# Norms by logarithm and exponential, state decay on ScalarE, two alternating filling banks and a new scan order in a streaming encoder layer

## What was changed

- **Norms.** The square goes to VectorE (`squares_of`, two heads ahead). `lengths` takes the logarithm of the sum plus eps and then, in a second instruction with a scale of -0.5, the exponential; VectorE's reciprocals (norms and `on`) go. In the scan the last products of `on` are a step of their own, `og`.
- **State.** S becomes two buffers; the decay is a step `dec` of ScalarE (four copies of 128 columns with a scale) from one into the other; the sum of chunk 0 is a copy; `ks` of chunk 0 and the state product of `go` 0 go, and `vn` 0 reads the scaled values.
- **Fillings.** Even and odd tiles use banks 6 and 5 for their 512 columns and bank 7 for the other 128; five banks are left for the rounds. The plan of steps changes: norms 10 instead of 32, cumulative sums 2 (4), chunk products 27 (32), sel rounds 24 (12), xtr 3 (4), levels 30 (12), scan 16 (16).
- **Scan order** as in the diff; `vtok` and `mkT` become rounds that ScalarE copies.
- **Mix.** The gate half of tile 0 is loaded and split during the attention and multiplied first; pieces are spread up to unit 33.
- Some semaphores are merged, and `ms_rows` lies elsewhere.

```diff
@@ -106,10 +106,11 @@

-SCAN = (("ks", 0), ("vn", 0), ("go", 0), ("ds", 0), ("ks", 1), ("kst", 0), ("on", 0), ("vn", 1), ("ks", 4),
-        ("go", 1), ("ds", 1), ("vn", 4), ("ks", 2), ("on", 1), ("go", 4), ("vn", 2), ("on", 4), ("go", 2),
-        ("ds", 2), ("ks", 3), ("on", 2), ("ss", 0), ("ss", 1), ("vn", 3), ("ss", 2), ("ss", 3), ("go", 3),
-        ("vtok", 0), ("ss", 4), ("ss", 5), ("on", 3), ("ds", 3), ("mkT", 0), ("ss", 6), ("ss", 7))
+SCAN = (("vn", 0), ("go", 0), ("ds", 0), ("ks", 1), ("dec", 1), ("ks", 4), ("vn", 1), ("kst", 0), ("on", 0),
+        ("go", 1), ("ds", 1), ("vn", 4), ("ks", 2), ("dec", 2), ("og", 0), ("go", 4), ("vn", 2), ("on", 1),
+        ("go", 2), ("ds", 2), ("on", 4), ("ks", 3), ("dec", 3), ("og", 1), ("ss", 0), ("ss", 1), ("vn", 3), ("on", 2),
+        ("ss", 2), ("og", 4), ("go", 3), ("ds", 3), ("ss", 3), ("vtok", 0), ("vtok", 1), ("on", 3), ("og", 2),
+        ("ss", 4), ("ss", 5), ("ss", 6), ("mkT", 0), ("mkT", 1), ("og", 3), ("ss", 7))


 def scan_count(stage, t):
@@ -117,9 +118,9 @@
...


-ROUNDS += [(_x, scan_count(_x, _t)) for _x, _t in SCAN if _x not in ("vtok", "mkT")]
+ROUNDS += [(_x, scan_count(_x, _t)) for _x, _t in SCAN if _x not in ("dec", "og")]
...
-            k = FILL_NORM
-        elif stage in FILL_FIRST and n in FILL_FIRST[stage]:
+        if stage in FILL_FIRST and n in FILL_FIRST[stage]:
             k = FILL_FIRST[stage][n]
...
     return steps, ends


-FILL_NORM = 2
-FILL_EACH = {"grow": 3, "brow": 2, "ks": 2, "vn": 2, "go": 1, "ds": 2}
-FILL_FIRST = {"gcol": {0: 4}, "qk": {0: 4}, "kk": {4: 3}, "sel": {0: 3, **{n: 1 for n in range(6, 15)}},
-              "xtr": {0: 4}, "y": {0: 4, 4: 5, 8: 3},
-              "ks": {0: 0}, "vn": {0: 0}}
+FILL_EACH = {"grow": 2, "brow": 1, "sel": 1}
+FILL_FIRST = {"norm": {0: 3, **{n: 1 for n in range(2, 16, 2)}}, "gcol": {0: 2}, "qk": {0: 3}, "kk": {0: 1, 1: 1, 2: 1, 3: 1, 4: 5},
+              "sel": {0: 6, 3: 2, 6: 2, 9: 2, 12: 2}, "xtr": {0: 3},
+              "y": {0: 5, 4: 6, 8: 7}, "x": {0: 3, 4: 3}, "xt": {0: 3, 4: 3},
+              "vn": {0: 1, 1: 2, 3: 2, 4: 2}, "ks": {0: 1, 2: 2, 3: 2}, "go": {3: 1}, "on": {0: 1, 4: 1}, "ds": {3: 1}}
 FILL_STEPS, FILL_END = fill_plan()

...
-        S = heads(ring[:, 3072:3584])
+        S = [heads(ring[:, 3072:3584]), heads(arena[:, P0 + 4608:P0 + 5120])]
         r_sb = heads(ring[:, 3584:4096])

...
-        ms_rows = work[:, 1024:1024 + P]
+        ms_rows = arena[:, 6144:6144 + P]
+        first_raw = work[:, 1024:2048]
...
         NU = len(UNITS)
-        PIECE_STEP = [p * (NU - 1) // (PIECES - 1) for p in range(PIECES)]
+        PIECE_STEP = [p * (NU + 1) // (PIECES - 1) for p in range(PIECES)]
...
                 load(piece_raw[n % 2], w_piece[n], f"piece{n % 2}_in")
+                if n == cache_at(1) + 3:
+                    sp.wait_ge(sem("pv_mm"), UNITS.index(("ws", 0, 3)) + 1)
+                    load(first_raw, w_mix[0][:, 4 * P:], "first_in")
                 for p in range(4):
...
             sp.wait_ge(sem("first_out"), KT)
             sp.wait_ge(sem("pv_mm"), UNITS.index(("ws", 0, 3)) + 1)
-            stream_in(0, 0, w_mix[0], first=True)
+            stream_in(0, 0, w_mix[0][:, 0:4 * P], first=True)
...
-                            if f:
-                                pe.wait_ge(sem("fill_out"), f)
+                            if f >= 2:
+                                pe.wait_ge(sem("fill_out"), f - 1)
                         w = fill_w[f % 4][:, k * P:(k + 1) * P]
-                        pe.matmul(ps[6][:, :], w, x3[:, k, 0:NP], start=k == 0, stop=k == KT - 1)
+                        pe.matmul(ps[6 - f % 2][:, :], w, x3[:, k, 0:NP], start=k == 0, stop=k == KT - 1)
+                        if k == 0 and f:
+                            pe.wait_ge(sem("fill_tail"), f)
...
+                if stage in ("dec", "og"):
+                    return
...
                 fill_before(stage, n)
                 if stage == "ks" and t < 4:
-                    pe.wait_ge(sem("xt_out"), level_count(6, t) + 1)
-                    pe.wait_ge(sem("widened"), 2)
-                    if t >= 1:
-                        pe.wait_ge(sem("ds_out"), t)
-                    per_head("ks", n, k, lambda h: S[:, h, :])
+                    pe.wait_ge(sem("ds_out"), t)
+                    per_head("ks", n, k, lambda h: S[(t - 1) % 2][:, h, :])
...
                 if stage == "vn":
-                    pe.wait_ge(sem("r_out"), n + 1)
                     if t == 4:
                         pe.wait_ge(sem("xt0_out"), TT)
-                    r = r_streams if t == 4 else r_sb
+                    else:
+                        pe.wait_ge(sem("xt_out"), level_count(6, t) + 1)
+                    if t == 0:
+                        pe.wait_ge(sem("vtr_out"), 1)
+                    else:
+                        pe.wait_ge(sem("r_out"), n)
+                    r = {0: VB[:, 0], 4: r_streams}.get(t, r_sb)
                     per_head("vn", n, lambda h: XT[:, t, h, :], lambda h: r[:, h, :])
                 if stage == "go":
...
-                            pe.matmul(b[:, h, :], S[:, h, :], qkv3[:, h, tok(t)], start=True, stop=False)
-                            mm = pe.matmul(b[:, h, :], vn_sb[:, h, :], QKD[:, t, h, :], start=False, stop=True)
+                            if t:
+                                pe.matmul(b[:, h, :], S[(t - 1) % 2][:, h, :], qkv3[:, h, tok(t)], start=True,
+                                          stop=False)
+                            mm = pe.matmul(b[:, h, :], vn_sb[:, h, :], QKD[:, t, h, :], start=t == 0, stop=True)
...
                     n = 2 * i + s
+                    if first and s == 0:
+                        pe.wait_ge(sem("op_out"), 2)
...
+                        product3(4 * s + 2, KT, w_parts[s], 4, xp)
                     if first and s == 0:
                         pe.wait_ge(sem("xo_out"), 9)
...
+
+            def squares_of(n):
+                dve.tensor_tensor(sq[n % 2], qkv3[:, n, :], qkv3[:, n, :], ALU.mult).then_inc(sem("sq_out"), 1)
+
+            dve.wait_ge(sem("silu_out"), 8)
+            for n in range(2):
+                squares_of(n)
...
             for n in range(8):
-                dve.wait_ge(sem("norm_out"), 2 * n + 2)
-                then_wait(dve.reciprocal(rn[n % 2], rn[n % 2]))
+                if n < 6:
+                    dve.wait_ge(sem("norm_mm"), 2 * n + 2)
+                    squares_of(n + 2)
+                dve.wait_ge(sem("norm_exp"), n + 1)
                 dve.scalar_tensor_tensor(qkv3[:, n, :], qkv3[:, n, :], P ** -0.5 if n < H else 1.0, rn[n % 2],
                                          ALU.mult, ALU.mult).then_inc(sem("qk_norm"), 1)
...
-            then_wait(dve.memset(S, 0.0))
-            dve.sem_inc(sem("widened"), 1)
...
                     dve.tensor_tensor(r, r, VB[:, t], ALU.add).then_inc(sem("r_out"), 1)
                 if stage == "ds":
                     b = heads(result("ds", n)[:, :])
-                    then_wait(dve.tensor_tensor(S, S, bc(egl[:, t, :], P), ALU.mult))
-                    dve.tensor_tensor(S, S, b, ALU.add).then_inc(sem("ds_out"), 1)
+                    if t == 0:
+                        dve.tensor_copy(S[0], b).then_inc(sem("ds_out"), 1)
+                        return
+                    dve.wait_ge(sem("decayed"), t)
+                    dve.tensor_tensor(S[t % 2], S[t % 2], b, ALU.add).then_inc(sem("ds_out"), 1)
                 if stage == "vn" and t == 4:
                     dve.wait_ge(sem("vn_out"), n + 1)
...
                         stream_values(h + 2)
-                if stage == "on":
+                if stage == "og":
                     c = slice(t * P, (t + 1) * P)
                     o = oG[:, :, c]
-                    dve.wait_ge(sem("on_out"), n + 1)
-                    then_wait(dve.reciprocal(rn_o[n % 2], rn_o[n % 2]))
+                    dve.wait_ge(sem("on_exp"), n + 1)
                     then_wait(dve.scalar_tensor_tensor(o, o, nrm[:, 0:1], heads(rn_o[n % 2]), ALU.mult, ALU.mult))
                     if n == 0:
-                        dve.wait_ge(sem("z_out"), 1)
...
-                if n >= 1:
+                if 1 <= n <= NU:
                     back(n - 1)
+                if n == NU - 1:
+                    dve.wait_ge(sem("oh_out"), 1)
+                    dve.tensor_tensor(first_parts[1], first_raw, first_parts[0], ALU.subtract).then_inc(sem("op_out"), 1)
                 if n in PIECE_STEP[2::3]:
...
-                    act.copy(row[:, 0:NP], ps[6][:, :])
-                    act.copy(row[:, NP:TOK], ps[7][:, 0:P]).then_inc(sem("fill_out"), 1)
+                    act.copy(row[:, NP:TOK], ps[7][:, 0:P]).then_inc(sem("fill_tail"), 1)
+                    act.copy(row[:, 0:NP], ps[6 - (read[0] - 1) % 2][:, :]).then_inc(sem("fill_out"), 1)
...
-                    act.activation(to[n % 2][:, c], b, ACT.Sqrt, bias=eps[:, 0:1]).then_inc(sem(f"{stage}_out"), 1)
```

(29 more changed lines are left out.)

115 lines of the change are left out of this document (58 added, 57 removed).

## The computation

```python
h = x @ w_in     # gated DeltaNet q|k|v, decay a, beta b, gate z; window attention q|k|v; memory q; three gates
q = l2_normalize(silu(conv(q))) * 128 ** -0.5          # x * rsqrt(sum(x * x) + eps), 4 heads of 128
k = l2_normalize(silu(conv(k)))
# chunked delta rule per head: S is the 128 x 128 state, g the cumulated log decay of the chunk
v_new = u - w @ S
o = (q * exp(g)) @ S + qk @ v_new
S = S * exp(g_last) + (k * exp(g_last - g)).T @ v_new
o = o * rsqrt(mean(o * o) + eps) * norm_w * silu(z)
u = sum_b sigmoid(gate_b) * (branch_b @ w_branch[b])   # DeltaNet, window attention, memory attention
x = LN1(alpha * x + u @ w_o); x = LN2(alpha * x + relu(x @ w_up) ** 2 @ w_down)
```

## Where the time went without the edit

| what | value |
|---|---|
| median of 3 runs | 1261.36 us (1258.35 to 1261.37) |
| profiled execution | 1263.97 us, span 1262.2 us |
| TensorE busy | 1200.7 us, 95% |
| VectorE busy | 590.1 us, 47% |
| ScalarE busy | 403.1 us, 32% |
| GpSimd busy | 137.6 us, 11% |
| mean granted TensorE clock | 0.98 of full speed |

### Its profile

One profiled execution on the slowest core, in us unless ns is written; L12 is line 12 of the kernel. 1 busy time (PEld: TensorE's weight loads), 2 busy tenths in 40 slices (PEclk: granted clock), 3 DMA queues, 4 the chain that ended last, 5 costly groups with the idle time before them and its releaser, 6 DMA issues.

```text
span 1262.2 us, 18389 instructions
## 1 busy us (share of the span) xinstructions
PE 1200.7 (95%) x7395; PEld 1047.3 (83%) x7395; DVE 590.1 (47%) x817; ACT 403.1 (32%) x743; POOL 137.6 (11%) x100
## 2 busy tenths in 40 slices
PE   8998998799966999989999999999999999999997
PEld 8997566577544888869999988999988998998876
DVE  2664854543278556553333335444333332342337
ACT  4444311223222666672222222333321331232120
POOL 3330001412043222220000000200000000000000
PEclk9998999999987999999999999999999999999999
DMA  6226211004413332222212043022322222222222
GB/s 224 75 83 55 51 34 34 17 1 146 109 51 134 117 109 86 97 87 88 88 57 93 25 134 100 1 84 67 117 80 71 67 84 84 67 67 84 84 84 83
DMA packets 54378, 101.50 MB, mean 80 GB/s; under 512 B 12208, under 2 KB 33200, under 8 KB 53680
## 3 DMA queue, kind: packets, MB, share of 16 engines
q1 hardware_dynamic: 54320, 100.68, 25.6%
...
## 4 chain that ended last, share of the span: by engine, by line
PE 91%; DVE 5%; ACT 2%; DMA 1%; issue 1%; POOL 0%; SPq 0%; DVEq 0%; ACTq 0%
PE psum L599 46%; PE psum L1022 22%; PE psum L680 6%; PE psum L699 4%; PE psum L659 2%; PE psum L681 2%; PE psum L926 1%; DVE ring L1395 1%; PE psum L723 1%; PE psum L944 1%; PE psum L1031 1%; PE psum L905 1%; PE psum L890 1%; DMA x_sb<-xT 1%; PE psum L948 0%
## 5 line engine op out<-in xcount | busy, mean ns | idle before, releaser
L599 PE MATMUL psum<-x_high,w_high 128*128 128x320 f32 x768 | 178.6, 310 | 4.9 <-DVE w_low L1416 4.9
L599 PE MATMUL psum<-x_low,w_high 128*128 128x320 f32 x768 | 178.1, 309 | 0.0
L599 PE MATMUL psum<-x_high,w_low 128*128 128x320 f32 x768 | 177.9, 309 | 0.0
L1416 DVE TENSOR_TENSOR w_low<-raw,w_high 128x1024 fp32r<-128x1024 f32 (+1 forms) x80 | 108.0, 1351 | 134.7 <-ACT w_high L1844 133.4
L1844 ACT CAST w_high<-raw 128x1024 fp32r<-128x1024 f32 (+1 forms) x80 | 91.0, 1138 | 164.8 <-PE psum L1022 154.7
L599 PEld LDWEIGHTS psum<-x_high,w_high 128*128 128x128 f32 x768 | 129.6, 188 | 5.7 <-issue 3.9
L599 PEld LDWEIGHTS psum<-x_low,w_high 128*128 128x128 f32 x768 | 129.8, 188 | 0.0
L599 PEld LDWEIGHTS psum<-x_high,w_low 128*128 128x128 f32 x768 | 129.5, 188 | 0.0
L1022 PE MATMUL psum<-w_low,hid_high 128*128 128x512 f32 x280 | 109.7, 392 | 0.0
L1022 PE MATMUL psum<-w_high,hid_high 128*128 128x512 f32 x280 | 109.6, 392 | 0.0
L1022 PE MATMUL psum<-w_high,hid_low 128*128 128x512 f32 x280 | 109.6, 392 | 0.0
...
## 6 DMA issues: line engine op xcount, KB each, us to landing
...
raw<-w_mix SPq DMA_DIRECT2D x16, 768.0 KB, 4.2
...
```

Source lines behind the costliest of these rows:

```text
L599: mm = pe.matmul(ps[b0 + half][:, 0:HALF], weights[weight][:, c], act[part][:, k, half * HALF:(half + 1) * HALF], start=start and k == 0 a ...
L1416: dve.tensor_tensor(w_low[slot][:, 0:width], raw[slot][:, 0:width], w_high[slot][:, 0:width], ALU.subtract).then_inc(sem("low_out"), 1)
```

## Expected

TensorE's work plus its gaps was taken to bound the kernel. 6.6 - 8.0 - 21.9 - 5.5 = -28.8 us took the profiled 1263.97 to 1235.2, less 2.6 to the median: 1232.5 us; range 1213 to 1250.

## Timing with the edit

Faster: a run takes 1.6% less time than it did.

The changed kernel took 1240.95 us (median of 4, 1239.9 to 1242.4) against 1261.36 us: a ratio of 0.984, with an interval of 0.983 to 0.986. It is 20.4 us faster where 28.9 were forecast; 1240.95 lies inside the range.

The account below looks back on a forecast made before the run.

Parts of the forecast that it names:

- What bounds it: Whole kernel: TensorE's work plus its gaps; from 110 to 574 us it is busy 415.1 us and idle 48.9.
- Part 1: Norms, 110 to 177 us: 4.3 us per head on ScalarE, first qk product at 154.0; sum +6.6 us.
- The term for clock (+2.5): Norms: TensorE's last wait, some 4 us after its filling steps run out, costs clock; 2.5 us in the sum.
- Rival (a): Norms: no table switch between logarithm and exponential, 1.8 us per head on ScalarE; -15.4 us, 1217 in all; chance 0.16.
- Part 2: Chunk products, sel rounds and levels, 177 to 309 us: idle 6.6 instead of 13.5, half clock of 1.1 gone; -8.0 us.
- Part 3: Scan, 309 to 411 us: 80 us instead of 101.9, as 62.6 + 2.1 + 1.5 + 4 + about 10; -21.9 us.
- Rival (b): Scan: vn copies wait in ScalarE's in-order queue behind logarithm, exponential and switches; +10 us, 1242 in all; chance 0.11.
- 4 at the end for VectorE's last ss additions: End of the scan: TensorE waits 4 us for VectorE's last ss additions, taken to run at half speed beside GpSimd.
- Part 4: Passage to the mix: early gate half of tile 0 covers most of 4.0 us idle and 1.7 of clock; -5.5 us.
- (c): Norms and scan: a table switch costs twice 1.30 us; +21 in the norms, about +4 in the scan, 1258; chance 0.03.
- (d): Norms and chunk stage: TensorE's clock stays at 1.2 GHz; 10 us and about 45 more, 1287 in all; chance 0.06.
- (e): Whole kernel: gains do not add up because fillings only shift gaps; within 0.3% of 1261 us; chance 0.02.

Follow-up runs that it names:

- norm_sqrt: Changed kernel with the eight heads' norms by square root on ScalarE and reciprocal on VectorE again: 1250.94 us, ratio 0.992.
- one_set: Changed kernel with one table set holding both logarithm and exponential named ahead of the first small exponential: 1225.49 us, ratio 0.971.
- sel_read: Changed kernel with ScalarE emptying the full filling row before the first three picks of the sel rounds: 1231.03 us, ratio 0.976.
- one_bank: The sel_read kernel with one filling bank and six banks for the other products, as before the change: 1235.81 us, ratio 0.980.
- dec_dve: Changed kernel with the state's decay on VectorE again, into the second buffer and in the new order: 1240.54 us, ratio 0.984.
- on_sqrt: Changed kernel with the scan's output norm by square root on ScalarE and reciprocal on VectorE again: 1245.89 us, ratio 0.989.
- mix_late: Changed kernel with the passage to the mix as before (no early gate half of tile 0, pieces up to unit 31): 1246.3 us, ratio 0.988.

## Review

### Why the prediction was right or wrong

**What bounds it, and Part 1: right.** The norms' pace was forecast at 4.3 us per head and measured at 4.31. The first qk product came 1 us early, and that was there before the stage. norm_sqrt and one_set vary this term alone, and each moves the total by what it moves the first qk product, within 2 us. The term for clock (+2.5) was expected behind the norms' last wait. In the norms the lower clock was covered by ScalarE, but the stretch behind lost about as much at two other places: 2.2 us behind the wait of 5.41 and 1.7 behind that of 2.38. So its busy time of 146.7 agrees with the forecast's 147.0 by luck.

**Rival (a): fell, but its price was right.** A load stands at each change, so the forecast's case held. The price of the other case, 15.4 us, was measured as 15.5 once the set was named (13.7 between the profiled executions, and 13.5 at the first qk product, where the rival said 13).

**Part 2: wrong by 7.5 us.** Two steps of it failed.
- "The 3.2 before the sel rounds is covered: six instead of three steps stand between kk 4 and the first round." The steps were counted, but not what each of them needs. A new row begins in the second of them, and its last 128 columns need bank 7 emptied by an engine that is itself waiting at the picks. 5.4 us of idle time in place of none; sel_read shows that it was all avoidable.
- "It waits 1.3 at four chunks, 5.2." Four chunks measured 1.4; but chunk 0 has no kk product and one filling step less, and there the qk product of chunk 1 waited 2.4. Sum 7.9 instead of 5.2.

A slip is in the sum too: 5.2 and 1.1 leave an idle time of 6.3 and not 6.6 (and 25 x 1.08 is 27.0); it changes nothing.

The row waits on the 512-column bank did go, as forecast: one_bank puts back 7.5 us of them and costs 4.8. The sign "row waits of the fillings gone" did not come true all the same: those on bank 7 are left, 3.1 us in the norms and 5.4 ahead of the sel rounds.

**Part 3: right as a sum (79.8 against 80), in part by luck.** Up to the first score product it is 67.7 us (314.10 to 381.81) against 66.2 (62.6 + 2.1 + 1.5), and behind that 12.1 against 14. The waits hold singly: memory step 0 waited 1.4 (1.5 forecast), the first vn copy 0.8 (0.8), the mkv copy 1.3 (1.3). "The decay is off this chain" is confirmed by dec_dve. That the reciprocals put back would cost only their last 3.3 us, as the theory of on_sqrt had it, isn't so: it was 5, at the scan's end. Rival (b) fell: no wait of TensorE in the scan names ScalarE's queue behind a switch, and the only vn copy waited for took 0.8.

The end of the scan was right in size and not in kind. The "4 at the end for VectorE's last ss additions" did not come; instead piece 0 waited 3.7. Its ground was misread: the row of 2.02 is a decay, which took 0.69 in the other chunks, so a third of the speed and not half, and the ss additions took 0.67 to 0.69 in both kernels. The chain of the changed kernel shows it:

```profile
377.02 5.65 DMA ring<-w_piece
382.76 0.63 ACT piece_high L1805
383.38 2.85 issue
386.23 0.87 PE psum L602 x2
```

The load took 5.65 us, nearly the 5.96 of the earlier trace rows. The 2.85 behind it are GpSimd: it was still at the low parts of x (until 384.4) when piece 0's high part was ready, and then took 1.73 for the piece's own low part.

**Part 4: right.** -5.5 forecast, 5.35 measured by mix_late. From piece 1 to the end the changed kernel gained 7.2; the other 1.7 was not taken apart.

**Rivals (c), (d) and (e): fell.** A switch cost 1.30, not twice that. The clock stood at 0.85 in the norms and 0.97 from 153 to 314, so it recovered behind the norms. The gain of 1.6% is clear of the 0.3% of (e).

**The base.** The sum was made against a profiled execution and moved to the median by the 2.6 us that it lay above. The new kernel's lay 1.05 below its own. These 3.7 us of the 8.5 are scatter between executions and no mechanism.
